# A two-layer mixer kernel: another order of units in its mix stage, and the causal mask added on TensorE

### What does this kernel compute?

```python
def rg_lru(x, w_a, b_a, w_x, b_x, lam):
    xb = x.reshape(B, S, RNN_BLOCKS, RNN_BW)
    r = jax.nn.sigmoid(jnp.einsum('bsnc,ncd->bsnd', xb, w_a).reshape(B, S, C) + b_a)
    i = jax.nn.sigmoid(jnp.einsum('bsnc,ncd->bsnd', xb, w_x).reshape(B, S, C) + b_x)
    log_a = -RG_C * r * jax.nn.softplus(-lam)
    u = jnp.sqrt(-jnp.expm1(2.0 * log_a)) * (i * x)
    # h[t] = exp(log_a[t]) * h[t-1] + u[t]

def forgetting_attention(q, k, v, f_logit, f_b, q_g, k_g):   # 8 heads of 128
    q, k = rms_norm(q, q_g), rms_norm(k, k_g)                # per head
    dcum = jnp.cumsum(jax.nn.log_sigmoid(f_logit + f_b), axis=1)
    s = q @ k.T / sqrt(128) + dcum[query] - dcum[key]
    s = where(key <= query, s, -inf)
    return softmax(s) @ v

h = rms_norm(x, mix_norm[i])
rx, rgate, q, k, v, f_logit, ga, gb = jnp.split(h @ w_in[i], split_idx, axis=-1)
rx = causal_dwconv(rx, conv_w[i], conv_b[i])                 # 4 taps
ya = (rg_lru(rx, ...) * jax.nn.gelu(rgate)) @ w_rnn_out[i]
yb = forgetting_attention(q, k, v, f_logit, ...) @ w_attn_out[i]
merged = sigmoid(ga + mb_a) * ya + sigmoid(gb + mb_b) * yb
x = x + merged @ w_o[i]
```

### What does the change do?

The order of the units becomes: conv input and first merge gate in turn (4 of each), 4 gelu gates, 8 query and key units, 4 value units, 4 second merge gates, 4 recurrence outputs, then attention outputs and `w_o` as before. The 8 heads start in the last value unit and run through the second merge gates and three recurrence outputs; one more step ends the last head. The forget chain starts in the gelu units and puts one term of its series beside each query or key unit. The mask becomes a matmul of the identity by the mask matrix into the scores' PSUM bank; VectorE's copy of the scores goes, the maxima and the exponential read PSUM, and ScalarE scales the probabilities. q and k are normalised by one instruction. The recurrence works on pairs of chunks, its first pair between value units. Loads follow the new order.

```diff
--- before.py
+++ after.py
...
+M_RX, M_GA, M_RG, M_QK, M_V, M_GB, M_RNN, M_ATT, M_WO = 0, 1, 8, 12, 20, 24, 28, 32, 36
+M_HEADS = M_V + 3
...
                 def head_scores(h):
 
                     pe.wait_ge(qkn_done, l * HEADS + (h + 1))
+                    if h >= 1:
+                        pe.wait_ge(exp_done, l * HEADS + h)
+                    if h == 0:
+                        pe.wait_ge(low_there, l + 1)
                     pick = picks[0:HEADS, h:h + 1].to_broadcast([HEADS, P])
                     for b in range(2):
                         o = ps[:, 5, b * P:b * P + (b + 1) * P]
                         nc.tensor.matmul(o, Qb[:, h, b * P:(b + 1) * P], Kb[:, h, 0:(b + 1) * P], start=True, stop=False)
+                        nc.tensor.matmul(o[:, b * P:(b + 1) * P], picks[:], lowr[:], start=False, stop=False)
                         nc.tensor.matmul(two(o) if b else o, pick, dhigh[:, 0:2, :] if b else dhigh[:, 0, :], start=False, stop=False)
                         mm = nc.tensor.matmul(o, pick, dlow[:, 0:(b + 1) * P], start=False, stop=True)
                     mm.then_inc(s_done, 1)
...
-                for st in range(HEADS):
-                    u = Unit(k + 20 + st)
-                    linear(u, part(Hh, T), part(Hl, T), T, tiles=(0,))
+                    pe.wait_ge(ya_done, l * 4 + kc // 2 + 1)
+
+                for i in range(8):
+                    gates(i)
+                    linear(Unit(k + M_QK + i), part(Hh, T), part(Hl, T), T)
+                    if i in (2, 4, 6):
+                        qk_sums(i // 2 - 1)
+
+                def last_sums():
+                    qk_sums(3)
+
+                def no_head():
+                    return
+
+                for hp in range(3):
+                    values_unit(hp, last_sums if hp == 0 else no_head)
+
+                def step_middle(st):
+
                     if st >= 2:
                         head_values(st - 2)
-                    spread(st)
-                    linear(u, part(Hh, T), part(Hl, T), T, tiles=(1,))
+                    if st < HEADS:
+                        spread(st)
+
+                def step_end(st):
+
                     if st == 1:
                         pe.wait_ge(rg_tanh, l * 8 + 8)
                     if st >= 1:
                         turn_probs(st - 1)
-                    head_scores(st)
+                    if st < HEADS:
+                        head_scores(st)
+
+                def first_head():
+                    step_middle(0)
+
+                values_unit(3, first_head)
+                step_end(0)
+                for j in range(4):
+                    u = Unit(k + M_GB + j)
+                    linear(u, part(Hh, T), part(Hl, T), T, tiles=(0,))
+                    step_middle(1 + j)
+                    linear(u, part(Hh, T), part(Hl, T), T, tiles=(1,))
+                    step_end(1 + j)
+                for j in range(4):
+                    u = Unit(k + M_RNN + j)
+                    linear(u, part(Fh, T), part(Fl, T), T, ready=ya_ready if j == 0 else None, tiles=(0,))
+                    step_middle(5 + j)
+                    linear(u, part(Fh, T), part(Fl, T), T, tiles=(1,))
+                    step_end(5 + j)
...
-                for j in range(4):
-                    u = Unit(k + 28 + j)
-                    linear(u, part(Fh, T), part(Fl, T), T, ready=ya_ready if j == 0 else None, tiles=(0,))
-                    if j < 2:
-                        head_values(HEADS - 2 + j)
-                    linear(u, part(Fh, T), part(Fl, T), T, tiles=(1,))
-                    if j == 0:
-                        turn_probs(HEADS - 1)
-                for j in range(4):
-                    linear(Unit(k + 32 + j), part(Fh, T, 1), part(Fl, T, 1), T, ready=o_ready if j == 0 else None)
+                def last_values():
+                    head_values(HEADS - 1)
+
+                for j in range(4):
+                    linear(Unit(k + M_ATT + j), part(Fh, T, 1), part(Fl, T, 1), T, ready=o_ready if j == 0 else None,
+                           between={3: last_values} if j == 0 else {})
...
+                def y_high(jp):
+
+                    act.wait_ge(y_done, l * 4 + (jp + 1))
+                    nc.scalar.activation(Fh[:, 0, 2 * jp:2 * jp + 2, :], two(Pp[:, jp % 2, :]), ACT.Copy).then_inc(yh_done, 1)
+
+                def merge_gate(u, gate, j, r):
+
+                    act.wait_ge(mm_done, u.mm_done(1))
+                    for t in range(2):
+                        c = 2 * j + t
+                        ins = nc.scalar.activation(gate[:, c, :], bank(u, t, T), ACT.Tanh, scale=0.5,
+                                                   bias=half[:, r + c:r + c + 1])
+                    ins.then_inc(banks_free[u.par], 1)
+
...
+                    u = Unit(k + M_GA + 2 * j)
+                    stream(u)
+                    merge_gate(u, gateA, j, R_MERGE)
+                for j in range(4):
+                    u = Unit(k + M_RG + j)
                     hi(u.later(2), 0)
+                    if j == 1:
+                        act.wait_ge(f_in, l + 1)
+                        nc.scalar.activation(fe, fz, ACT.Abs).then_inc(f_abs, 1)
+                        act.wait_ge(f_abs, l * 2 + 1)
+                        nc.scalar.activation(fe, fe, ACT.Exp, scale=-1.0).then_inc(f_abs, 1)
...
+                act.wait_ge(qk_ss, l * 4 + 4)
+                nc.scalar.activation(rqk[:], ps[:, 5, 0:T], ACT.Sqrt, bias=eps[:, 0:1], scale=1.0 / P) \
+                    .then_inc(qk_std, 1)
+                act.wait_ge(keep_done, l * C + C)
+                nc.scalar.activation(keep[:], keep[:], ACT.Sqrt, scale=-1.0).then_inc(root_done, 1)
+                tanh_table()
+                stream(Unit(k + M_V))
+                stream(Unit(k + M_V + 1))
+                y_high(0)
+                stream(Unit(k + M_V + 2))
...
-                        ins = nc.scalar.activation(scores[:, sl], scores[:, sl], ACT.Exp, bias=tiny[:, b:b + 1],
+                        ins = nc.scalar.activation(scores[:, sl], ps[:, 5, sl], ACT.Exp, bias=tiny[:, b:b + 1],
                                                    accum_out=tiny[:, 2 + b:3 + b])
                     ins.then_inc(exp_done, 1)
 
-                for st in range(HEADS):
-                    u = Unit(k + 20 + st)
+                def normalise(h):
+                    act.wait_ge(r_done, l * HEADS + (h + 1))
+                    for b, sl in enumerate((slice(0, P), slice(P, 3 * P))):
+                        ins = nc.scalar.activation(scores[:, sl], scores[:, sl], ACT.Copy, scale=tiny[:, 4 + b:5 + b])
+                    ins.then_inc(pn_done, 1)
+
+                for st in range(HEADS + 1):
+                    u = Unit(k + M_HEADS + st)
                     hi(u.later(2), 0)
                     if st >= 2:
                         head_out(st - 2)
                     hi(u.later(2), 1)
                     if st >= 1:
                         copy_probs(st - 1)
-                    head_exp(st)
-                    if st < 4:
-                        for j in (2 * st, 2 * st + 1):
-                            act.wait_ge(y_done, l * C + (j + 1))
-                            nc.scalar.activation(Fh[:, 0, j, :], Pp[:, j % 2, T:2 * T], ACT.Copy).then_inc(yh_done, 1)
-                    act.wait_ge(mm_done, u.mm_done(1))
-                    for t in range(2):
-                        c, r = 2 * (st % 4) + t, R_MERGE + 2 * st + t
-                        ins = nc.scalar.activation((gateA if st < 4 else Gb)[:, c, :], bank(u, t, T), ACT.Tanh, scale=0.5,
-                                                   bias=half[:, r:r + 1])
-                    ins.then_inc(banks_free[u.par], 1)
-                for j in range(4):
-                    u = Unit(k + 28 + j)
-                    hi(u.later(2), 0)
-                    if j < 2:
-                        head_out(HEADS - 2 + j)
-                    hi(u.later(2), 1)
+                    if u.k < k + M_GB + 4 and st >= 1:
+                        merge_gate(u, Gb, st - 1, R_MERGE + C)
+                    if st == 0:
+                        y_high(1)
+                    if st < HEADS:
+                        head_exp(st)
+                        if 1 <= st < 3:
+                            y_high(1 + st)
+                        normalise(st)
...
+                    if j < 7:
+                        log1p_terms(fsq, facc, (15 - 2 * j,))
                     else:
-                        hp = i - 8
...
+                def recurrence(jp):
+
+                    a = slice(2 * jp, 2 * jp + 2)
+                    if jp == 0:
+                        dve.wait_ge(root_done, l + 1)
+                    stt(Xc[:, a, :], Xc[:, a, :], 0.5, keep[:, a, :], ALU.mult, ALU.mult)
+                    dve.drain()
+                    for j in (2 * jp, 2 * jp + 1):
+                        V.tensor_tensor_scan(Xc[:, j, :], decay[:, j, :], Xc[:, j, :], 0.0, ALU.mult, ALU.add)
+                    dve.drain()
```

(179 more changed lines are left out.)

179 lines of the change are left out of this document (57 added, 122 removed).

### What did one profiled run look like?

The page is one execution under the profiler, slowest core; times in us unless marked ns, Lnnn a source line. Parts: engine busy times, 40 slices in busy tenths (PEclk is TensorE's granted clock), DMA queues, the critical chain, the costliest instruction groups (busy, mean ns, idle before and its releaser), DMA issues.

```text
span 3284.5 us, 50078 instructions
## 1 busy us (share of the span) xinstructions
PE 3154.8 (96%) x20653; PEld 2779.8 (85%) x20653; DVE 2180.6 (66%) x3695; ACT 1333.6 (41%) x2052; POOL 2.3 (0%) x6
## 2 busy tenths in 40 slices
PE   8999899999999899998999999899999999999999
PEld 8999899998999799996888865678887888874898
DVE  6677767666677667666766499666665676465555
ACT  4445445455445445454222342432224222336444
POOL 0000000000000000000000000000000000000000
PEclk9999999999999899998999999999999999998999
DMA  7665346646665346645454331354444454340563
GB/s 208 186 200 167 117 139 183 182 133 187 183 203 162 121 133 185 182 154 160 141 149 131 115 94 52 112 157 129 141 128 141 128 154 146 105 148 13 173 185 106
DMA packets 672221, 478.89 MB, mean 146 GB/s; under 512 B 22527, under 2 KB 671097, under 8 KB 671993
## 3 DMA queue, kind: packets, MB, share of 16 engines
q1 hardware_dynamic: 671993, 475.68, 48.3%
HBM read 474.57 MB, written 1.05 MB: 145 GB/s over the span
## 4 chain that ended last, share of the span: by engine, by line
PE 81%; DVE 10%; ACT 5%; DVEq 3%; issue 1%; DMA 0%; SPq 0%; ACTq 0%
PE ps L628 24%; PE ps L630 24%; PE ps L629 24%; DVE Pp L1569 3%; DVE wl L1577 3%; ACT wh L1151 2%; DVEq L2119 2%; PE ps L1105 1%; PE ps L1084 1%; DVE Hl L1569 1%; PE ps L689 1%; DVE Xx L1569 1%; PE ps L1095 1%; DVEq L1640 1%; PE ps L917 0%
## 5 line engine op out<-in xcount | busy, mean ns | idle before, releaser
L1577 DVE TENSOR_TENSOR wl<-raw,wh 128x1024 fp32r<-128x1024 f32 (+2 forms) x780 | 920.8, 1185 | 739.8 <-ACT wh L1151 738.3
L1151 ACT ACTIVATE wh<-raw 128x1024 fp32r<-128x1024 f32 (+2 forms) x780 | 792.9, 1026 | 1408.4 <-PE ps L630 1368.2
L628 PE MATMUL ps<-Fh,wh 128*128 128x256 f32 (+1 forms) x3200 | 974.5, 305 | 13.8 <-DVE Fl L2141 5.1
L629 PE MATMUL ps<-Fl,wh 128*128 128x256 f32 (+1 forms) x3200 | 971.2, 304 | 0.0
L630 PE MATMUL ps<-Fh,wl 128*128 128x256 f32 (+1 forms) x3200 | 971.0, 303 | 0.0
L628 PE MATMUL ps<-Hh,wh 128*128 128x256 f32 (+1 forms) x2672 | 911.3, 341 | 41.2 <-DVE Hl L1569 13.8
L629 PE MATMUL ps<-Hl,wh 128*128 128x256 f32 (+1 forms) x2672 | 895.5, 335 | 0.0
L630 PE MATMUL ps<-Hh,wl 128*128 128x256 f32 (+1 forms) x2672 | 894.9, 335 | 0.0
L628 PEld LDWEIGHTS ps<-Fh,wh 128*128 128x128 f32 x3200 | 614.2, 192 | 40.9 <-issue 10.9
L630 PEld LDWEIGHTS ps<-Fh,wl 128*128 128x128 f32 x3200 | 614.3, 192 | 23.5
L629 PEld LDWEIGHTS ps<-Fl,wh 128*128 128x128 f32 x3200 | 614.3, 192 | 22.9
(11 more groups left out here) (288 smaller groups left out, 2184.5 us busy)
## 6 DMA issues: line engine op xcount, KB each, us to landing
raw<-in_ffn_w_in SPq DMA_DIRECT2D x176, 512.0 KB, 5.0
raw<-in_ffn_wi SPq DMA_DIRECT2D x176, 512.0 KB, 5.2
raw<-in_ada_w SPq DMA_DIRECT2D x144, 512.0 KB, 4.4
raw<-in_w_in SPq DMA_DIRECT2D x112, 512.0 KB, 4.5
raw<-in_ffn_w_out SPq DMA_DIRECT2D x64, 512.0 KB, 4.4
raw<-in_ffn_wo SPq DMA_DIRECT2D x64, 512.0 KB, 4.7
raw<-in_ffn_w_out SPq DMA_DIRECT2D x32, 384.0 KB, 3.8
raw<-in_ffn_wo SPq DMA_DIRECT2D x32, 384.0 KB, 3.8
```

The lines of the kernel that those rows point to most:

```text
L628: nc.tensor.matmul(o, wh[:, u.par, kc, w], xh(kc), start=(kc == 0), stop=False)
L629: nc.tensor.matmul(o, wh[:, u.par, kc, w], xl(kc), start=False, stop=False)
L1151: nc.scalar.activation(tile_of(wh[:, u.par], t, n), tile_of(raw[:, u.slot], t, n), ACT.Copy) \
L1577: V.tensor_tensor(tile_of(wl[:, u.par], t, n), tile_of(raw[:, u.slot], t, n), tile_of(wh[:, u.par], t, n).bitcast(F32), ALU.subtract).then ...
```

### What were the times without the change?

| | |
|---|---|
| median of 3 runs | 3286.08 us (3283.57 to 3286.64) |
| span of the profiled execution | 3284.5 us |
| TensorE matmul busy | 3154.8 us (96%) |
| VectorE busy | 2180.6 us (66%) |
| ScalarE busy | 1333.6 us (41%) |
| mean HBM rate | 145 GB/s |

### Did it help?

Faster: a run takes 1.5% less time than it did.

The changed kernel takes 3237.74 us (median; 3237.1 to 3238.14) against 3286.36 us: a ratio of 0.985, 95% interval 0.9838 to 0.9861, or 48.6 us less.

The account below looks back on a forecast made before the run. The prediction took TensorE to bound the kernel, busy for 3154.8 of 3284.5 us. Its sum was 3286 - 22 (waits) - 10 (clock) + 6 (masks) = 3260 us, between 3238 and 3282.

Parts of the forecast that it names:

- Waits of 29.6 us on TensorE, three quarters to go: Mix stage: waits for queries and keys 13.5, convolution 6.0, low weight halves 5.5, forget chain 4.6 us; 22 us expected back.
- The low clock, 14.9 us in three windows, 10 us back: Head stretches: granted clock 0.85, 0.89, 0.91 costs 5.1, 3.3, 6.5 us against full clock; some 10 us expected back.
- the forecast gain of 26 us: Whole kernel, from 3286 to 3260 us: 22 us less waits, 10 us less low clock, 6 us more for masks.
- Waits and clock as two separate losses: Mix stage: TensorE's idle time and the lower clock beside it entered the sum as separate terms, 22 and 10 us.
- The masks on TensorE, at most 6 us: Head scores: 32 new matmuls of 128 columns, at most about 6 us added, from 0.175 us per matmul of 256 columns.
- The risk named for the other side: Value units and early head steps, both layers: TensorE waits some 5 us more, clock stays low; about 3295 us, slower 0.09.

### Why was the prediction right in direction and half of the size?

**The main cause.** The gain of 48.6 us came from three waits of the mix stage for VectorE that no longer pace TensorE. About 26 us lie in the head stage: a loop from one head's scores over the mask copies, the exponential, the recurrence and the next weight split to the next head's q and k took 12.0 us and more in four steps of each layer, where TensorE needs 9.0 us; in the changed kernel every step behind the first takes 9.15 us. About 17 us lie in the value units, where the forget chain held up the first head, and about 7 us in the conv units. With the old head step put back in the new order the kernel took 3280.0 us, 42 us more than changed; with the forget chain put back beside the value units it took 3268.8 us, 31 us more. The conv units' share is read from the traces alone: TensorE's 6.0 us of waits for the convolution are gone, and the stage is 3.6 and 3.7 us shorter in the two layers. No run undid that part, but the eight traces agree on it: 54.7 to 54.8 us in each layer of the two kernels with the old order, 50.4 to 51.1 us in the six with the new one. Nor do single undoings add up to the gain: they measure how much each loop would hold the new order back.

**Waits of 29.6 us on TensorE, three quarters to go.** The prediction counted four waits for VectorE (for q and k, for the convolution, for low halves of weights in the value units, for the forget chain) and expected 22 us of them back, as the rest of the value stage would still crowd VectorE. The causes were right, and the caution was wrong: all four waits went, and TensorE's idle time fell by 28.1 us.

**The low clock, 14.9 us in three windows, 10 us back.** This is the step that failed most. The prediction read the clock in three windows of the head stage and expected two thirds of what it costs there to return, with no row for the third that would stay. The length of a stretch times the missing share of the clock gives 26.6 us over the conv, value and early head stretches of both layers, of which 17.2 us in the heads. The prediction had no window for the conv and value units (9.4 us), and in the second layer its window left out the first 5.5 us of the slow head stretch. After the change 3.0 us are left. So about 24 us of busy time came back; less the masks' 2.2 us that is near the 21.1 us by which TensorE's busy time fell. Of the 23 us that the forecast gain of 26 us fell short, about 14 us are the clock's, 6 us the waits' and 4 us the masks'.

**Waits and clock as two separate losses.** As a sum the two count the lost time once; as causes they are not separate in the head stage. With 24 matmuls of filler ahead of the scores of four heads in each layer, the kernel before held a clock of 0.98 instead of 0.84 there, had nearly no wait for q and k left, and took 3285.3 us, ratio 0.9997. The filler takes up 2.9 us of each step itself, so the time alone does not decide; but q and k were still ready only 11.7 to 12.0 us after the scores of the head before, against 11.8 to 13.0 us without filler. An estimate from these steps: the full clock alone is worth 3 us in the eight of them, not the 17.2 us that the missing share makes. The lost time belonged to the step of 12 us; TensorE spent it idle in one step and in part at half clock in the next. Four steps of each layer at 11.9 to 13.1 us against 9.0 us are 26 us in the trace of the kernel before, and could have been read there: from the starts of the score matmuls, against the four later heads that have no recurrence.

The page "TensorE: Matmul & The Clock Gate" of the Trainium skill, in its section "HAM oscillation — how this bites in real kernels", counts, for one kernel with few rows, the throttled time times (1 − 1.2/2.4) as extra time on the wall. The head stage here differs: the clock came back and the loop stayed long. The conv units with filler in the head stage say the same, 54.8 us in the second layer at a clock of 1.00 as at 0.94 without. The low clock does cost its time where TensorE is the slower one: behind the first head's wait in the kernel before, where q and k were ready at 370.1 us and the scores started at 371.7 us, and in the last long step with the old head step put back, 12.1 us without a gap at a clock of 0.72.

**The masks on TensorE, at most 6 us.** They cost 2.2 us by the length of a step, 9.16 against 9.02 us. With the mask and scalings put back on VectorE alone, the kernel took 3238.1 us, the same as changed. So this part neither won nor lost anything measurable once q and k come first in the step.

**What made the loop short.** No part alone in the heads carries it. With only the recurrence back at the step ends the kernel took 3239.1 us: steps of 9.3 us at most, close to TensorE's own pace. With q and k moved behind the weight split as well it took 3262.0 us; with mask, scalings and the rest of the old step too, 3280.0 us. In these runs the loop's length is free up to TensorE's 9.1 us, and what goes beyond that is paid in every such step.

**The risk named for the other side** was that VectorE's work ahead of the first heads makes TensorE wait some 5 us longer at the value units and at each early head step of both layers. It did not: TensorE had no gap from 271.5 to 452 us. The 3295 us given for it is 9 us above the kernel before, which fits 5 us once in each layer; 5 us at each of those places would have been several times as much.

**The old step in the new order** is longer than in the old one: five steps of 12.1 to 12.9 us in the first layer, against four of 12.0 to 12.3 us. By the trace, the recurrence in pairs makes VectorE's loop up to 0.9 us longer there, and the fifth step is TensorE's at the low clock; no run took the two apart.

### What carries over to other kernels?

Where a repeated step exists in two forms, with and without a side job, compare the time from one start to the next of the same instruction: the difference times the count is an estimate of what removing the cause is worth, and it holds idle time and slow clock together (26 us here, and the head stage became 26 us shorter). A filler that takes the place of idle time shows by the run's time only that it costs nothing; whether the other engine's loop became shorter has to be read from that engine's own rows. An engine that works in order should do first in a step what another engine waits for, and put its side work where it would wait itself. Moving work off an engine paid here only as far as its loop was longer than the step of the engine that bounds the kernel.

### What did the runs show of the hardware?

In two slow stretches of TensorE the granted clock fell 0.5 and 1.4 us after it had gone on behind a gap, so much of a slow stretch can lie in the next step, which has no gap of its own. Behind the gap that ended at 354.0 us in the kernel before, the matmuls of 256 columns started 0.21 us apart from 354.5 us on; behind the one that ended at 366.7 us they started 0.12 us apart until 368.2 us, and then 0.21 us apart, the lower of the two levels, until 371.4 us. Short matmuls that follow one another overlap in their records: a mask matmul of 128 columns shows 358 ns in its record, and adds 0.07 us to a step (0.14 us for two).
